# Expert output rows written to DRAM as 64 rows of 4 KB by two VectorE operations, in place of 128 half rows of 2 KB by one

## The chip, the cores and the metric

The kernel runs on one core of a Trainium2 chip. The metric is the device time of one launch in microseconds, the median of several runs.

## The reference, cut to what matters

One step of a hybrid trunk layer on 640 tokens (512 latent, 128 context) of width D = 1024, all in float32: attention of two kinds, an output projection, and then the mixture of experts around which the change lies. Each token picks one of 4 groups and, inside it, 2 of 8 experts; an expert is a SwiGLU of hidden width 256:

```
for e in range(N_EXPERTS):                       # 32
    hdn = jax.nn.silu(t @ expert_w_gate[e]) * (t @ expert_w_up[e])
    y = y + combine[:, e:e + 1] * (hdn @ expert_w_down[e]).astype(jnp.float32)
...
x = x + g2 * y
y_out = rmsnorm(x, final_norm_w)
```

`g2` is a row of 1024 factors, one for latent and one for context tokens. 640 tokens with 2 picks make 1280 rows of 1024 values that the experts produce.

## The kernel before, in words

Attention, the projections and the router fill the first 536 us or so. Then each expert gets one block of up to 64 slots (`SLOTS`), 32 blocks in all; more blocks would be run in a loop if an expert had over 64 picks, and with these inputs there are none. Slots without a token have a row number beyond the table, and the indirect DMAs skip them.

For expert e the engines do this (n = e % 2 is the buffer):

- SP (SyncE) loads the weights of expert e + 7 into one of 7 places: gate and up, 1 MB each (L526, L527), once the matmuls of gate and up of expert e are over (`gu_filled`), and down, 1 MB (L530), once those of down are (`y_filled`).
- POOL (GpSimd) gathers the token rows of an expert, five experts ahead, by an indirect DMA (L738) from `hn_dram`: 64 rows of 4 KB. A copy (L733) takes the column of row numbers first.
- PE (TensorE) turns the tokens (L1842, 8 transposes) and does gate and up (L1851, 32 matmuls), then the transposition of the hidden values (L1859), then down (L1867, 8 matmuls). The order on PE is written out: gate_up(e+1), turn_tokens(e+2), down(e), turn_hidden(e+1). The down product has 64 slots by 1024 columns. It is kept in one PSUM bank `bank[4 + n]` as 128 partitions by 512 columns: partitions 0 to 63 hold columns 0 to 511 of the 64 slots, partitions 64 to 127 hold columns 512 to 1023.
- ACT (ScalarE) drains the turned tokens (L988) and does the silu (L994).
- DVE (VectorE) runs, in this order, hidden(e+1) (L1449), expert_rows(e) (L1470), hidden_columns(e+1) (L1455), row_factors(e+1) (L1463). `expert_rows` multiplies the down product by the slot's weight and by the factors g2 and writes the result to `yb[n]` in SBUF. `hidden_columns` makes the operand that down(e+1) waits for (`hidT_ready`).
- POOL then scatters `yb[n]` to the DRAM table `ys_dram` (L747), again behind a copy of the row numbers (L744), once `expert_rows(e)` has signalled `y_ready`. The copy waits for it on POOL in program order, behind the gather of expert e + 5.

When all scatters have landed, SP reads the table back (L607), two picks of 4 KB for each token, and DVE adds the picks and x (L1508, L1509), forms the last norm (with ACT L1019 and POOL L780) and multiplies (L1502), and SP writes the outputs (L613).

In the kernel before, `ys_dram` has 2560 rows of 512 values. Slot s sends its two half rows from partitions s and 64 + s to the rows 4 * token + 2 * pick and the one after it. `host_constants` holds the numbers for that (`C_SCA`, `C_OUT`), and L1415 compares with 4 * 512 to tell which slots hold context tokens.

Of the kernel before, what the change touches and what calls it, by code (L numbers as in the profile page):

```python
# [5 lines left out]
P = 128  # L6
D = 1024
KC = D // P
N_LAT = 512
N_CTX = 128  # L10
T = N_LAT + N_CTX
TILES = T // P
# [11 lines left out]
SLOTS = 64  # L24
MAX_OVER = 19
BLOCKS = NE + MAX_OVER
NOWHERE = 65536
# [27 lines left out]
C_SCA = C_GAT + 2 * TILES  # L55
C_OUT = C_SCA + 2 * TILES
# [7 lines left out]
F32 = mybir.dt.float32  # L64
I32 = mybir.dt.int32
U32 = mybir.dt.uint32
ALU = mybir.AluOpType
# [112 lines left out]
def build(nc, inp, outs):  # L180
# [10 lines left out]
    with ExitStack() as ctx:  # L191
# [7 lines left out]
        mod_raw = nc.dram_tensor("mod_sums", (2, 4 * D), F32).ap()  # L199
        mod_dram = nc.dram_tensor("mod_rows", (2, 6 * D), F32).ap()  # L200
        hn_dram = nc.dram_tensor("hn_rows", (T, D), F32).ap()
        ys_dram = nc.dram_tensor("pick_rows", (2 * T * 2, 512), F32).ap()
        x2_dram = nc.dram_tensor("x2_rows", (T, D), F32).ap()


# [5 lines left out]
        G = sb("attention", [P, 5 * 4 * T])  # L211
# [17 lines left out]
        sidx = sb("slot_rows", [P, BLOCKS], I32)  # L229
        sidxc = [sb(f"slot_rows_now{n}", [P, 1], I32) for n in range(2)]  # L230
# [3 lines left out]
        ctxslot = sb("slot_is_context", [P, BLOCKS])  # L234
# [76 lines left out]
        g2s = [A[:, 9 * UNIT + n * 512:9 * UNIT + (n + 1) * 512] for n in range(2)]  # L311
# [4 lines left out]
        exgu = [v[:, 0:2 * UNIT].rearrange("p (a k f) -> p a k f", a=2, k=KC) for v in exb]  # L316
        xg = [G[0:SLOTS, n * D:(n + 1) * D] for n in range(TOKS)]
        xte = [G[:, 3 * D + n * 512:3 * D + (n + 1) * 512].rearrange("p (k s) -> p k s", k=KC) for n in range(2)]
        yb = [G[:, 4 * D + n * 512:4 * D + (n + 1) * 512] for n in range(2)]
        e0 = 5 * 4 * T - 6 * P  # L320
        sil = [G[:, e0 + n * P:e0 + (n + 1) * P] for n in range(2)]
        hid = [G[:, e0 + (2 + n) * P:e0 + (3 + n) * P] for n in range(2)]
# [31 lines left out]
        bank = [ctx.enter_context(nc.psum_tensor(f"bank{n}", [P, 512], F32)) for n in range(8)]  # L354
# [10 lines left out]
        def bk(job):  # L365
            return bank[where(job)[0]]
# [37 lines left out]
        for i in range(len(IN_ITEMS)):  # L404
            n = i - LEVEL_AFTER + 1
# [22 lines left out]
        for job, block in plan_outputs():  # L428
            n = BLOCKS_OUT.index(block) if block else None
# [71 lines left out]
        hid_turned, hidT_ready, y_ready = sem("hidden_turned"), sem("hidden_turned_ready"), sem("expert_rows_ready")  # L501
        ys_written = [sem(f"expert_rows_written{n}") for n in range(2)]
        x2_written, x2_written_ctx, s_g2 = sem("x2_written"), sem("context_x2_written"), sem("g2_landed")
        ov_gu_landed, ov_dn_landed = sem("overflow_gate_up_landed"), sem("overflow_down_landed")
        idxc_set, sidxc_set = sem("slot_tokens_set"), sem("slot_rows_set")
# [12 lines left out]
        def _(sp):  # L518
# [83 lines left out]
                    load_down(e, OVER_SLOT, ov_dn_landed)  # L602
            sp.wait_ge(ys_written[0], n_over * 16 + 16 * (NE // 2))
            sp.wait_ge(ys_written[1], 16 * (NE // 2))
            picks = ys_dram.rearrange("(t r) n -> t (r n)", r=4)
            for t in range(TILES):
                sp.dma_start(yp[t], picks[t * P:(t + 1) * P, :]).then_inc(yp_landed[t], 16)  # L607
            ya = y_sample.rearrange("a t d -> (a t) d")
# [11 lines left out]
        def _(pool):  # L620
# [60 lines left out]
            for i, (name, _, w) in enumerate(IN_ITEMS):  # L681
                if name in ("rq", "rk"):
                    for c in range(2):
                        a, h = ("rq", "rk").index(name), 2 * ((i - 3) % 2) + c
                        n = 2 * (i - 3) + c
# [55 lines left out]
            def scatter_rows(e, n, col):  # L741
                pool.wait_ge(y_ready, e + 1)
                pool.sem_inc(scatters_begun, 1)
                nc.gpsimd.tensor_copy(sidxc[n][:, :], sidx[:, col]).then_inc(sidxc_set, 1)  # L744
                pool.wait_ge(sidxc_set, e + 1)
                pool.sem_inc(scatters_begun, 1)
                pool.indirect_dma_start(ys_dram[:, :], bass.IndirectOffsetOnAxis(ap=sidxc[n][:, :].bitcast(U32), axis=0), yb[n], None,  # L747
                                        bounds_check=2 * T * 2 - 1, oob_is_err=False).then_inc(ys_written[n], 16)

            nc.gpsimd.memset(none[:, :], 0.0).then_inc(none_set, 1)  # L750
            dve.wait(pool, "idx")
# [271 lines left out]
        def _(dv):  # L1023
# [7 lines left out]
            v = nc.vector  # L1031
# [89 lines left out]
            for i, (name, _, w) in enumerate(IN_ITEMS):  # L1121
                if name == "glr":
                    dv.wait_ge(s_cols, 16 * 6)
                    for d in range(2):
                        for g in range(2):
                            for part, lo, hi in (("lat", 0, N_LAT), ("ctx", N_LAT, T)):
                                job = ("z", d, g, part)
                                is_filled(dv, job)
                                ins = v.tensor_scalar(cum[:, d, g, lo:hi], bk(job)[:, 0:hi - lo], gbias[:, d, g:g + 1], None, ALU.add)
# [6 lines left out]
                    for d in range(2):  # L1136
                        for g in range(2):
                            for t in range(TILES):
                                tt = slice(t * P, (t + 1) * P)
                                ins = v.tensor_tensor_scan(cum[:, d, g, tt], ones_s, lqk[:, d, g, tt], 0.0, ALU.mult, ALU.add)  # L1140
# [4 lines left out]
                if rots_after(i, 0) is not None or i in (3, 4, 5, 6):  # L1145
                    for c in range(2):
# [4 lines left out]
                        job = ("rot", *j)  # L1151
# [9 lines left out]
                n = i - LEVEL_AFTER  # L1161
# [19 lines left out]
                if i == CARRY_AFTER + 1:  # L1181
                    dv.wait_ge(s_gs0, 32)
                    for n in range(4):
                        for d in range(2):
                            job = ("gu", d, n)
# [61 lines left out]
            for job, b in plan_outputs():  # L1247
                if job[0] == "o":
                    n = BLOCKS_OUT.index(b)
# [162 lines left out]
            dve.done(v.memset(st3[:, 3:4], 0.0), "idx")  # L1412
            job = ("sidx",)
            is_filled(dv, job)
            v.tensor_scalar(ctxslot[:, :], bk(job)[:, 0:BLOCKS], float(4 * N_LAT - NOWHERE), None, ALU.is_ge)  # L1415
            drains(v.tensor_scalar(sidx[:, :], bk(job)[:, 0:BLOCKS], kiota[:, C_OUT - C_IOTA:C_OUT - C_IOTA + 1], None, ALU.add), job)
            is_drained(dv, job)
            dve.done(v.memset(st3[:, 2:3], 0.0), "sidx")
# [46 lines left out]
            def expert_rows(e, n, written, weight):  # L1465
                dv.wait_ge(factors_ready, e + 1)
                dv.wait_ge(y_filled, e + 1)
                if written is not None:
                    dv.wait_ge(ys_written[n], written)
                v.scalar_tensor_tensor(yb[n], bank[4 + n][:, :], weight, g2s[n], ALU.mult, ALU.mult).then_inc(y_ready, 1)  # L1470

            for h in range(2):
                dv.wait_ge(s_hnw[h], 16 * (3 - h))
# [430 lines left out]
def host_constants():  # L1904

    import numpy as np
    f = np.float32
    c = np.zeros((P, C_END), f)
    c[:, C_IDENT:C_IDENT + P] = np.eye(P)
    half, quarter = P // 2, P // 4  # L1910
    rot = np.zeros((P, P), f)
    for base in (0, half):
        for i in range(quarter):
            rot[base + quarter + i, base + i] = -1.0
            rot[base + i, base + quarter + i] = 1.0
    c[:, C_ROT:C_ROT + P] = rot
    freqs = f(10000.0) ** (-np.arange(quarter, dtype=f) / f(quarter))
    t = np.arange(N_LAT)
    pos = np.stack([(t // GRID_W).astype(f), (t % GRID_W).astype(f)])
    for p in range(P):  # L1920
        ang = (pos[p // half] * freqs[p % quarter]).astype(f)
        c[p, C_COS:C_COS + N_LAT] = np.cos(ang)
        c[p, C_SIN:C_SIN + N_LAT] = np.sin(ang)
    i, j = np.arange(P)[:, None], np.arange(P)[None, :]
    for n, h in enumerate(LEVELS[1:]):
        c[:, C_MASK + n * P:C_MASK + (n + 1) * P] = (i // (2 * h) == j // (2 * h)) & (i // h != j // h)
    c[:, C_MASK + 6 * P:C_MASK + 7 * P] = np.eye(P)
    c[:, C_ONES:C_ONES + P] = 1.0
    c[:, C_TRI:C_TRI + P] = i < j
    c[:, C_IOTA:C_IOTA + 64] = np.arange(64)  # L1930
    c[:, C_IOTA + 64:C_IOTA + 73] = SLOTS * np.arange(1, 10)
    c[:, C_TOK:C_TOK + TILES] = np.arange(P)[:, None] + P * np.arange(TILES)
    tok = c[:, C_TOK:C_TOK + TILES]
    for k in range(2):
        c[:, C_GAT + k * TILES:C_GAT + (k + 1) * TILES] = tok - NOWHERE
        c[:, C_SCA + k * TILES:C_SCA + (k + 1) * TILES] = 4 * tok + 2 * k - NOWHERE
    c[:, C_OUT] = NOWHERE + np.arange(P) // SLOTS
    c[:, C_POS] = np.arange(P)
    c[:, C_POS + 1] = P - 1 - np.arange(P)
    for half in range(2):  # L1940
        for a in range(2):
            c[:, C_SEL + 2 * half + a] = (np.arange(P) // 64 == half) & (np.arange(P) % 32 == a)
    c[:, C_ONE] = (np.arange(P) % 32) // 8 == 2
    rc = np.zeros((P, R_END), f)
    rel = (np.arange(STRIP)[None, :] - np.arange(P)[:, None] - (N_LAT - P)).astype(f)
    rc[:, R_RELF:R_RELF + STRIP] = np.maximum(rel, 0)
    rc[:, R_RELB:R_RELB + STRIP] = np.maximum(-rel, 0)
    rc[:, R_TF:R_TF + N_LAT] = t + 1
    rc[:, R_TB:R_TB + N_LAT] = N_LAT - t
    return c, rc  # L1950
# [26 lines left out]
```

## Time and profile before

| what | value |
|---|---|
| median of 3 runs | 839.02 us (838.27 to 839.62) |
| profiled execution, its own time | 835.24 us |
| its span, first to last instruction | 833.5 us |
| PE busy | 723.8 us (87%) |
| DVE busy | 392.8 us (47%) |
| POOL busy | 207.0 us (25%) |
| ACT busy | 155.6 us (19%) |
| mean granted TensorE clock | 0.951 |

Times of rows are microseconds from the start of the span unless marked ns. "PEld" is TensorE's weight load, "SPq" SP issuing a DMA. The DMA share is the mean busy share of the core's 16 DMA engines; it can stand a little above 1.

### The profile page before, as it was taken

What the parts mean: (1) busy time and instruction counts of PE and PEld (TensorE: products, weight loads), DVE (VectorE), ACT (ScalarE), POOL (GpSimd) and SP (SyncE); (2) the same over time, 40 slices, a digit from 0 to 9 for tenths busy, and PEclk for the clock granted to TensorE, in tenths of its full rate; (3) what the DMA queues carried; (4) which work ended last, traced back from release to release, by engine and by line L of the source; (5) the groups of instructions that cost most, each with busy time, mean ns of one, the idle gap of its engine ahead of it and who ended that gap; (6) DMA issues with size and microseconds to landing.
All of it is one profiled execution on the core that took longest, in us unless ns stands there. A gap on an engine that the chain in (4) does not pass through costs nothing.

```text
span 833.5 us, 10843 instructions
## 1 busy us (share of the span) xinstructions
PE 723.8 (87%) x4297; PEld 466.6 (56%) x4297; DVE 392.8 (47%) x782; ACT 155.6 (19%) x257; POOL 207.0 (25%) x239
## 2 busy tenths in 40 slices
PE   2999995999999999999899999889999777778730
PEld 0655453558888556577688886445554433344410
DVE  0270499687576774755825334713223212211227
ACT  1331322012323215412201111111111001001002
POOL 5100044133333101112300000124444333322213
PEclk9999998899999999999999999989999999999975
DMA  9953403413333343335139417949999999999955
GB/s 301 367 196 110 149 1 104 149 52 100 102 102 101 103 151 113 127 117 145 49 142 399 193 77 275 382 144 362 384 370 387 397 384 392 397 385 389 389 199 240
DMA packets 74307, 186.02 MB, mean 223 GB/s; under 512 B 10012, under 2 KB 47044, under 8 KB 65296
## 3 DMA queue, kind: packets, MB, share of 16 engines
q1 hardware_dynamic: 62688, 159.94, 52.0%
q0 software_dynamic: 6144, 12.83, 4.8%
q10 hardware_dynamic: 5424, 12.55, 4.0%
q8 instruction: 35, 0.57, 0.3%
q14 instruction: 16, 0.13, 0.0%
HBM read 174.48 MB, written 17.10 MB: 230 GB/s over the span
## 4 chain that ended last, share of the span: by engine, by line
PE 61%; DMA 13%; DVE 11%; SPq 8%; issue 3%; ACT 2%; POOL 2%; DVEq 0%; POOLq 0%; ACTq 0%
PE bank L1634 18%; DMA weights_x_h<-in_expert_w_up 9%; PE bank L1851 7%; PE bank L1797 7%; PE bank L1624 4%; PE bank L1867 4%; SPq L527 3%; DVE qkv_gates_tables L1114 3%; SPq L526 3%; DMA weights_x_h<-in_w_ada 2%; PE bank L1753 2%; PE bank L1662 2%; SPq L530 2%; PE bank L1744 2%; PE bank L1696 2%
## 5 line engine op out<-in xcount | busy, mean ns | idle before, releaser
L1634 PE MATMUL bank<-weights_x_h 128*128 128x128 f32 (+3 forms) x672 | 189.0, 442 | 1.4 <-DVE weights_x_h L1080 1.4
L1634 PEld LDWEIGHTS bank<-weights_x_h 128*128 128x128 f32 (+1 forms) x672 | 102.9, 190 | 88.5 <-issue 86.5
L1851 PE MATMUL bank<-qkv_gates_tables,attention 128*64 128x256 f32 x480 | 60.0, 407 | 15.2 <-DMA qkv_gates_tables<-in_expert_w_up 14.3
L1449 DVE TENSOR_TENSOR attention<-attention,bank 128x128 f32<-128x128 f32 x32 | 9.2, 288 | 134.8 <-ACT attention L994 134.8
L1624 PE MATMUL bank<-weights_x_h 128*128 128x256 f32 x320 | 70.3, 380 | 0.0
L1624 PEld LDWEIGHTS bank<-weights_x_h 128*128 128x128 f32 x320 | 60.4, 190 | 9.3 <-DVE attention L1098 0.8
L1851 PE MATMUL bank<-weights_x_h,attention 128*64 128x256 f32 x416 | 50.9, 400 | 15.0 <-DMA weights_x_h<-in_expert_w_up 15.0
L1797 PE MATMUL bank<-weights_x_h 128*128 128x256 f32 x256 | 56.2, 380 | 0.0
L1851 PEld LDWEIGHTS bank<-qkv_gates_tables,attention 128*64 128x64 f32 x480 | 35.9, 146 | 34.9 <-DMA qkv_gates_tables<-in_expert_w_up 15.8
L653 POOL TENSOR_TENSOR small<-small 128x1 f32<-128x1 f32 (+1 forms) x20 | 15.7, 785 | 153.7 <-DVE small L1035 153.7
L1470 DVE SCALAR_TENSOR_TENSOR attention<-bank,slot_weights,qkv_gates_tables 128x512 f32<-128x512 f32 x32 | 24.0, 751 | 61.7 <-PE bank L1867 61.7
L1797 PEld LDWEIGHTS bank<-weights_x_h 128*128 128x128 f32 x256 | 48.4, 190 | 6.5
L1114 DVE SCALAR_TENSOR_TENSOR qkv_gates_tables<-weights_x_h,small,qkv_gates_tables 128x256 f32<-128x256 f32 x112 | 51.1, 531 | 0.0
L1851 PEld LDWEIGHTS bank<-weights_x_h,attention 128*64 128x64 f32 x416 | 30.2, 143 | 31.9 <-DMA weights_x_h<-in_expert_w_up 16.3
L1114 DVE SCALAR_TENSOR_TENSOR weights_x_h<-weights_x_h,small 128x256 f32<-128x256 f32 x112 | 48.0, 502 | 0.0
L994 ACT ACTIVATE attention<-bank 128x128 f32<-128x128 f32 x32 | 8.9, 278 | 202.6 <-PE bank L1851 197.4
L687 POOL TENSOR_TENSOR qkv_gates_tables<-qkv_gates_tables 128x512 f32<-128x512 f32 x8 | 15.1, 1893 | 112.9 <-ACT qkv_gates_tables L882 112.9
L747 POOL DMA_INDIRECT pick_rows<-attention,slot_rows_now x32 | 32.5, 1015 | 28.1 <-POOL slot_rows_now L744 28.1
L738 POOL DMA_INDIRECT attention<-hn_rows,slot_tokens_now x32 | 31.5, 986 | 28.0 <-POOL slot_tokens_now L733 24.6
L744 POOL COPY slot_rows_now<-slot_rows 128x1 int32<-128x1 int32 x32 | 22.5, 703 | 43.7 <-DVE attention L1470 43.7
L733 POOL COPY slot_tokens_now<-slot_tokens 64x1 int32<-64x1 int32 x32 | 5.8, 182 | 101.5 <-PE bank L1842 73.9
L1662 PE MATMUL bank<-attention 64*128 64x128 f32 x320 | 21.6, 289 | 8.5 <-DVE qkv_gates_tables L1155 8.5
(286 smaller groups left out, 1009.3 us busy)
## 6 DMA issues: line engine op xcount, KB each, us to landing
weights_x_h<-in_w_ada SPq DMA_DIRECT2D x24, 1024.0 KB, 6.9
qkv_gates_tables<-in_expert_w_gate SPq DMA_DIRECT2D x15, 1024.0 KB
qkv_gates_tables<-in_expert_w_up SPq DMA_DIRECT2D x15, 1024.0 KB
qkv_gates_tables<-in_expert_w_down SPq DMA_DIRECT2D x15, 1024.0 KB, 26.5
weights_x_h<-in_w_in SPq DMA_DIRECT2D x14, 1024.0 KB, 7.5
weights_x_h<-in_expert_w_gate SPq DMA_DIRECT2D x13, 1024.0 KB
weights_x_h<-in_expert_w_up SPq DMA_DIRECT2D x13, 1024.0 KB
weights_x_h<-in_expert_w_down SPq DMA_DIRECT2D x13, 1024.0 KB
```

Source lines behind the costliest of these rows:

```text
L526: sp.dma_start(exb[b][:, 0:UNIT], ewg_v[bass.ds(e * P, P), :]).then_inc(s, 16)
L527: sp.dma_start(exb[b][:, UNIT:2 * UNIT], ewu_v[bass.ds(e * P, P), :]).then_inc(s, 16)
L738: pool.indirect_dma_start(xg[b], None, hn_dram[:, :], bass.IndirectOffsetOnAxis(ap=idxc[b][:, :].bitcast(U32), axis=0), bounds_check=T - 1 ...
L747: pool.indirect_dma_start(ys_dram[:, :], bass.IndirectOffsetOnAxis(ap=sidxc[n][:, :].bitcast(U32), axis=0), yb[n], None, bounds_check=2 * ...
L1114: ins = v.scalar_tensor_tensor(acc, w[:, k], cS[:, a, k:k + 1], acc, ALU.mult, ALU.add)
L1470: v.scalar_tensor_tensor(yb[n], bank[4 + n][:, :], weight, g2s[n], ALU.mult, ALU.mult).then_inc(y_ready, 1)
L1624: ins = mm(ps[:, 0:ITEM], hT[:, k, t * P:(t + 1) * P], wt[:, k, :], start=(k == 0), stop=(k == KC - 1))
L1634: ins = mm(ps[0:m, 0:hi - lo], wt[:, k, c * m:(c + 1) * m], hT[:, k, lo:hi], start=(k == 0), stop=(k == KC - 1))
L1662: ins = mm(halves[a][:, o:o + P], keys, lqk[pp, 0, g, tt], start=True, stop=True)
L1797: ins = mm(ps[:, 0:ITEM], hT[:, k, t * P:(t + 1) * P], wt[:, k, :], start=(k == 0), stop=(k == KC - 1))
L1851: ins = mm(bank[2 + n][j * SLOTS:(j + 1) * SLOTS, 0:2 * P], xte[n][:, k, :], exgu[b][:, :, k, j * P:(j + 1) * P], start=(k == 0), stop=(k ...
L1867: ins = mm(bank[4 + n][half * SLOTS:(half + 1) * SLOTS, :], hidT[n][:, j, :], exd[b][:, j, half * 512:(half + 1) * 512], start=(j == 0), s ...
```

## The change

The table gets 1280 rows of 1024 values. `yb[n]` becomes 64 partitions by 1024 columns: buffer 0 on partitions 0 to 63, buffer 1 on partitions 64 to 127, in the same columns. `expert_rows` becomes two operations of 64 partitions by 512 columns: one for the lower half of the PSUM bank, one for the upper, both written to the half that the buffer has; in each expert one of the two so writes to other partitions than it reads. Only the second signals `y_ready`. The copy of row numbers and the scatter have 64 rows. The bytes in the table and the way they are read back are the same. Row numbers and the limit for context slots are halved to suit.

```
-        ys_dram = nc.dram_tensor("pick_rows", (2 * T * 2, 512), F32).ap()
+        ys_dram = nc.dram_tensor("pick_rows", (2 * T, D), F32).ap()
-        yb = [G[:, 4 * D + n * 512:4 * D + (n + 1) * 512] for n in range(2)]
+        yb = [G[n * SLOTS:(n + 1) * SLOTS, 4 * D:5 * D] for n in range(2)]
-            picks = ys_dram.rearrange("(t r) n -> t (r n)", r=4)
+            picks = ys_dram.rearrange("(t r) n -> t (r n)", r=2)
             def scatter_rows(e, n, col):
                 pool.wait_ge(y_ready, e + 1)
                 pool.sem_inc(scatters_begun, 1)
-                nc.gpsimd.tensor_copy(sidxc[n][:, :], sidx[:, col]).then_inc(sidxc_set, 1)
+                rows = slice(0, SLOTS)
+                nc.gpsimd.tensor_copy(sidxc[n][rows, :], sidx[rows, col]).then_inc(sidxc_set, 1)
                 pool.wait_ge(sidxc_set, e + 1)
                 pool.sem_inc(scatters_begun, 1)
-                pool.indirect_dma_start(ys_dram[:, :], bass.IndirectOffsetOnAxis(ap=sidxc[n][:, :].bitcast(U32), axis=0), yb[n], None,
-                                        bounds_check=2 * T * 2 - 1, oob_is_err=False).then_inc(ys_written[n], 16)
+                pool.indirect_dma_start(ys_dram[:, :], bass.IndirectOffsetOnAxis(ap=sidxc[n][rows, :].bitcast(U32), axis=0), yb[n], None,
+                                        bounds_check=2 * T - 1, oob_is_err=False).then_inc(ys_written[n], 16)
-            v.tensor_scalar(ctxslot[:, :], bk(job)[:, 0:BLOCKS], float(4 * N_LAT - NOWHERE), None, ALU.is_ge)
+            v.tensor_scalar(ctxslot[:, :], bk(job)[:, 0:BLOCKS], float(2 * N_LAT - NOWHERE), None, ALU.is_ge)
-                v.scalar_tensor_tensor(yb[n], bank[4 + n][:, :], weight, g2s[n], ALU.mult, ALU.mult).then_inc(y_ready, 1)
+                for half in range(2):
+                    rows, cols = slice(half * SLOTS, (half + 1) * SLOTS), slice(half * 512, (half + 1) * 512)
+                    ins = v.scalar_tensor_tensor(yb[n][:, cols], bank[4 + n][rows, :], weight[rows, :], g2s[n][rows, :], ALU.mult, ALU.mult)
+                ins.then_inc(y_ready, 1)
-        c[:, C_SCA + k * TILES:C_SCA + (k + 1) * TILES] = 4 * tok + 2 * k - NOWHERE
-    c[:, C_OUT] = NOWHERE + np.arange(P) // SLOTS
+        c[:, C_SCA + k * TILES:C_SCA + (k + 1) * TILES] = 2 * tok + k - NOWHERE
+    c[:, C_OUT] = NOWHERE
```

## Rows read from the trace of the kernel before

**Rows 1.** The page, part 2: DMA share in tenths, 40 slices of 20.8 us
```profile
DMA  9953403413333343335139417949999999999955
```

**Rows 2.** Busy time by stretch: engine busy us (instructions), granted clock, DMA share, GB/s
```profile
565.00:636.00 71.00, 71.00 (x550) 38.05 (x547) 20.84 (x44) 9.71 (x23) 32.52 (x45) 1.00 1.02 380
638.00:785.00 147.00, 115.03 (x803) 60.27 (x803) 31.94 (x67) 13.99 (x32) 45.09 (x62) 0.93 1.02 393
791.00:804.40 13.40, 7.59 (x49) 3.49 (x49) 2.89 (x6) 0.28 (x1) 4.17 (x6) 0.94 0.28 110
...
803.00:804.00 1.00, 0.00 (x0) 0.00 (x0) 0.00 (x0) 0.00 (x0) 0.00 (x0) 0.50 0.46 172
```

**Rows 3.** Waits, 560 to 834 us: us in total, times, longest
```profile
PE bank L1851 <- DMA weights_x_h<-in_expert_w_up: 15.0, 7, 3.1
PE bank L1851 <- DMA qkv_gates_tables<-in_expert_w_up: 14.3, 7, 3.0
...
PE bank L1851 <- DMA attention<-in_expert_w_up: 4.0, 2, 3.0
```

**Rows 4.** Timeline, 568 to 573 us: start, us, engine line, [idle before]
```profile
568.38 0.75 DVE L1470 SCALAR_TENSOR_TENSOR attention<-bank,slot_weights,qkv_gates_tables 128x512 f32<-128x512 f32 x1 [1.98 <-PE bank L1867]
...
569.05 0.28 DVE L1455 COPY attention<-bank 128x128 f32<-128x128 f32 x1
569.25 0.74 DVE L1463 SCALAR_TENSOR_TENSOR qkv_gates_tables<-onorm,slot_is_context 128x512 f32<-128x512 f32 x1
...
570.92 1.03 POOL L747 DMA_INDIRECT pick_rows<-attention,slot_rows_now  x1 [0.89 <-POOL slot_rows_now L744]
...
572.70 1.94 PE L1867 MATMUL bank<-qkv_gates_tables,attention 128*64 128x512 f32 x8
...
572.84 0.18 POOL L733 COPY slot_tokens_now<-slot_tokens 64x1 int32<-64x1 int32 x1 [0.89 <-PE bank L1842]
```

**Rows 5.** The chain that ended last, from the last weights: start, us, what
```profile
765.84 25.25 DMA weights_x_h<-in_expert_w_up
791.13 3.67 PE bank L1851 x32
794.80 1.72 PE bank L1867 x8
796.52 0.26 PE bank L1859
796.78 0.90 issue
797.67 1.95 PE bank L1867 x8
799.71 0.76 DVE attention L1470
...
800.62 0.20 POOL slot_rows_now L744
...
801.67 2.62 DMA pick_rows<-attention,slot_rows_now
804.35 4.84 DMA weights_x_h<-pick_rows
```

**Rows 6.** Timeline of DVE, 796 to 798 us
```profile
796.62 0.75 DVE L1470 SCALAR_TENSOR_TENSOR attention<-bank,slot_weights,qkv_gates_tables 128x512 f32<-128x512 f32 x1 [1.18 <-PE bank L1867]
797.29 0.28 DVE L1455 COPY attention<-bank 128x128 f32<-128x128 f32 x1
```

**Rows 7.** Groups by shape: busy us, mean ns of one, idle before
```profile
L1415 DVE TENSOR_SCALAR slot_is_context<-bank 128x51 f32<-128x51 f32 x1 | 0.2, 210 | 0.9 <-PE bank L1820 0.9
...
L1410 DVE TENSOR_SCALAR slot_tokens<-bank 64x51 int32<-64x51 f32 x1 | 0.2, 202 | 0.7 <-PE bank L1814 0.7
...
L747 POOL DMA_INDIRECT pick_rows<-attention,slot_rows_now x32 | 32.5, 1015 | 28.1 <-POOL slot_rows_now L744 28.1
L738 POOL DMA_INDIRECT attention<-hn_rows,slot_tokens_now x32 | 31.5, 986 | 28.0 <-POOL slot_tokens_now L733 24.6
...
L1508 DVE TENSOR_TENSOR weights_x_h<-weights_x_h 128x1024 f32<-128x1024 f32 x3 | 3.7, 1223 | 8.9 <-DMA weights_x_h<-pick_rows 8.9
```

**Rows 8.** The page, part 3: DMA queue: packets, MB, share of 16 engines
```profile
q1 hardware_dynamic: 62688, 159.94, 52.0%
q0 software_dynamic: 6144, 12.83, 4.8%
```

## The prediction, made before the changed kernel was run

> **What bounds the kernel now.** I read the profile in four steps. First, the strip of DMA shares [rows 1]: from the 28th slice (about 562 us) to the 38th (about 790 us) the 16 DMA engines are at nine tenths or more, and only there for long. That is the expert phase. Second, the table by stretch [rows 2] splits it. From 565 to 636 us PE is busy for all 71.00 us and the DMA share is 1.02; from 638 to 785 us PE is busy for 115.03 of 147 us and the share is still 1.02. So the DMA engines are full throughout, and PE is so only at first, while it eats the seven experts that had been loaded ahead. Third, the waits [rows 3]: PE waits for the last third of the weights (up) in 16 experts, 33.3 us in all, and for no other engine in such amounts. The moment at which the last weights land is set by the sum of the DMA work. Fourth, the chain [rows 5]: it comes out of the transfer of the last up weights at 791.1 us and then runs, with nothing to cover it, over PE, DVE, PE, DVE, POOL, the last scatter and the reading back of the table to the final norm. Of this tail the DMA share is 0.28 [rows 2], so here latencies count, not bandwidth.
>
> The change therefore has two places where it can matter: the cost of a scatter on the DMA engines up to 791 us, and the operations of DVE and POOL in the tail.
>
> **DVE, one operation becomes two.** The operation of 128 x 512 takes 0.75 us [rows 4]. An operation of DVE takes its time by columns: 51 columns from a PSUM bank took 202 ns on 64 partitions and 210 ns on 128 [rows 7], so half the partitions save nothing. Each of the two new operations has 512 columns and so costs 0.75 us alone. Behind one another they overlap a little: L1455, which does not need the result of L1470, starts 0.67 us after it [rows 4, 6]. So the pair takes 0.67 + 0.75 = 1.42 us, and all that follows on DVE or waits for `y_ready` is 0.67 us later. One of the two operations writes to the other half of the partitions; no row of before shows that. Bounds: 0 extra, or as long as the 1024-column row, 1.22 us [rows 7], that is 0.47 more per expert. I take 0, as the nearest row (the same operation, not crossing) has it; a gain from 64 partitions is excluded by the pair of 51-column rows, but for the low bound I keep half of 0.75 each, which would make the change free here.
>
> *Before 791 us* the 0.67 us is covered. In the stretch where PE has no gap, hidden_columns ends at 569.33 and the next down starts at 572.70 [rows 4]: 3.4 us of slack for 0.67. On POOL the scatter ends at 571.95 and the next copy, released by PE, starts at 572.84: 0.89 us of slack [rows 4], and behind that the gathers run several experts ahead. The scatter itself is wanted back only two experts later, when its buffer is written again. SP waits for PE's semaphores, not for DVE's. So 31 times the pair costs nothing; without that cover it would be 31 x 0.67 = 21 us.
>
> *In the tail* there are two places. (a) down(31) starts at 797.67, after 0.90 us of "issue" on PE [rows 5]. What it waits for is hidden_columns(31), which ran from 797.29 to 797.57, and that stood in the queue of DVE behind expert_rows(30), from 796.62 [rows 6]. PE had finished the transposition at 796.78. So expert_rows(30) is on the path, and its second operation moves down(31) by 0.67 us. (b) expert_rows(31), at 799.71 [rows 5], is followed by the copy and the scatter: 0.67 us more. Sum +1.34 us. The factors of expert 31 (L1463) move too, to about 798.9, and are still ready before 800.4; the scatter of 30 is off POOL at about 800.8 and y_ready(31) comes at about 801.8.
>
> **POOL.** 64 row numbers in place of 128: the gather with 64 takes 986 ns, the scatter with 128 takes 1015 [rows 7], -0.03 us each, on the path once. The copy without DVE beside it takes 0.20 us for 128 partitions [rows 5] and 0.18 for 64 [rows 4]: nothing. -0.03 in the tail.
>
> **DMA, 2 KB rows become 4 KB rows.** The bytes stay: 1280 rows x 4 KB = 5.24 MB. What may go is a cost by piece. The window 803 to 804 us holds the last scatter, nearly by itself: 172 GB/s at a share of 0.46, or 172 / (16 x 0.46) = 23.4 GB/s for a busy engine. The saturated stretch has 393 / (16 x 1.02) = 24.1 [rows 2], with nearly all of it weights in long rows. So 2 KB pieces are already moved at 97% of the rate of the weights. 5.24 MB at 23.4 are 224 engine-us, at 24.1 they are 217; the difference is 7 engine-us, over 16 engines 0.4 us in all. Wider bounds come from the queues [rows 8]. q0, POOL's queue, took 4.8% x 833.5 x 16 = 640 engine-us for 12.83 MB, 49.9 ns per KB. q1 took 52.0%, 6935 engine-us for 159.94 MB, 43.4 ns per KB. The excess of q0 is 6.5 x 12.83 = 84 engine-us, 5.2 us over 16 engines. If all of it were due to the 2 KB pieces, and 30 of the 32 scatters lie before 791 us, the change could save 4.9 us. If all of it were due to the gathers having only 64 partitions, the scatters would now pay the same, and the change would cost 4.9 us. I take -0.2 us, in the middle of 0 and -0.4, since the window of the last scatter is the only row with 2 KB pieces and little else. Both ends stay for the range.
>
> **Sum.** +1.34 - 0.03 - 0.2 = +1.1 us. On the profiled execution that is 835.24 + 1.1 = 836.3 us (span 834.6). The median of the runs is 3.8 us above the profiled execution; the same 1.1 on the median gives 840.1 us, +0.13%.
>
> **A rule of the Trainium skill that speaks against the change.** The row first: all of q0 has 49.9 ns per KB against 43.4 [rows 8], with gathers into 64 partitions making 5.24 of its 12.83 MB. "SBUF — State Buffer", section "Door 1: The DMA port swizzle", says that a transfer's bandwidth depends on how many of SBUF's 16 ports its partitions reach, and that 64 partitions of one half reach 8 of them. By that rule a scatter from one half could take its packets twice as long. Where the gathers did so, q0 would show 5.24 x 86.8 + 7.59 x 43.4 = 784 engine-us, 5.9% of the span; it shows 4.8%. The trace so bears out at most a small part of it, and it is the first rival below.
>
> **Rivals.**
> 1. *Scatters from one half are slower on the DMA engines.* For it: the excess of q0, if it sits in the gathers. Against it: the excess is 15% at most of q0 and may be waiting among weights. Half of the bound, 2.4 us, with 1.3 us of the tail is +3.7: 842.7 us; the full bound gives 845.2. Chance 0.17.
> 2. *The longer rows free the DMA engines, and the kernel gets faster.* Place: the full stretch up to 791 us, where each engine-us saved brings the last weights forward. For it: the same excess, if it sits in the 2 KB pieces. Against it: 23.4 against 24.1 GB/s. It decides once it saves more than 1.3 us, i.e. 22 engine-us of the 84. At half the bound, 2.4 - 1.3 = -1.1: 837.9 us; at the full one 835.4. Chance 0.17.
> 3. *The halved operations take half the time,* so that DVE and the tail stay as they are: 839.02 - 0.2 = 838.8 us. Against it the 51-column rows. Chance 0.04.
> 4. *Crossing to the other half costs.* Each of the two places in the tail has one crossing operation, 2 x 0.47 more: 841.0 us. Chance 0.07.
>
> **How the numbers follow.** The forecast has 0.55, by itself 839.3 to 841.0. A difference of 0.2% (1.7 us) is about what a measurement of this kernel can tell from no change. Faster by more than that (under 837.3): most of it from the lower half of rival 2, 0.09, and 0.02 of scatter of the measurement: 0.11. Slower by more (over 840.7): rival 1 0.15, rival 4 0.04, and 0.13 from the forecast, which lies only 0.6 us below the bound: 0.32. Within: 0.57. The range reaches half way into both DMA rivals: 838.0 to 842.8 us.
>
> **What would show it.** Right: L1470 x64, each 0.75 us, the second starting 0.67 us after the first; the wait before down(31) grown from 0.90 to about 1.57 us; from the start of the last gate_up to the start of the last scatter 11.9 us instead of 10.5; the last weights used at 791.1 give or take 0.5; PE's waits for up weights still near 33 us. Wrong: q0's share leaves 4.8% by more than 0.1, and the start of the last gate_up moves by over 1 us (rival 1 later, rival 2 earlier); L1470's groups at 0.4 us (3); or the two operations of a pair with different durations (4).

## The result, and the profile after

The changed kernel takes 841.43 us (median of 20 runs) against 838.52 us (median of 20 runs beside them): a ratio of 1.0040 (95% interval 1.0025 to 1.0055), +3.4 us, 2.1 to 4.6. Timed a second time beside the kernel before it came to 1.0028 (1.0013 to 1.0044), +2.4 us. It is slower; the forecast was +1.1 us. Both medians lie inside the range of 838.0 to 842.8 us. The whole first interval lies past 0.2%, while the prediction gave a change of at most 0.2% the larger chance, 0.57.

The page of the changed kernel, DMA share and queues (packets, MB, share of 16 engines):

```profile
DMA  9943403413333343335149417949999999999855
...
q1 hardware_dynamic: 62688, 159.94, 51.8%
q0 software_dynamic: 6144, 12.82, 4.9%
```

The strip is that of [rows 1]; POOL's queue q0 has 4.9% where it had 4.8 [rows 8], of a span that is 0.6% longer, with the same number of packets. In the kernel before, run again, q0 also shows 4.9%, so this line decides nothing; finer sums stand at the end of the experiments.

The changed kernel by stretch, as in [rows 2]:

```profile
565.00:636.00 71.00, 71.00 (x551) 38.22 (x549) 32.02 (x57) 9.62 (x22) 24.61 (x45) 1.00 1.02 372
638.00:785.00 147.00, 113.64 (x784) 59.42 (x784) 45.27 (x80) 13.99 (x32) 35.11 (x62) 0.92 1.02 391
...
808.00:809.00 1.00, 0.00 (x0) 0.00 (x0) 0.00 (x0) 0.00 (x0) 0.00 (x0) 0.84 0.72 160
```

PE is still without a gap in the first stretch and the DMA share is still 1.02 in both; DVE has 11 and 13 us more, POOL 8 and 10 us less. The last line is the last scatter, nearly alone: 160 GB/s at a share of 0.72, which is 160 / (16 x 0.72) = 13.9 GB/s for a busy engine, where the kernel before had 172 at 0.46, 23.4 GB/s.

The waits of PE, 560 to 842 us, as in [rows 3]:

```profile
PE bank L1855 <- DMA qkv_gates_tables<-in_expert_w_up: 16.8, 8, 3.2
...
PE bank L1855 <- DMA weights_x_h<-in_expert_w_up: 12.1, 6, 3.1
...
PE bank L1855 <- DMA attention<-in_expert_w_up: 4.5, 2, 2.9
```

33.4 us in 16 experts, against 33.3 in 16. What bounds most of the loaded stretch has not changed.

The timeline of one expert there, as in [rows 4] (L1473 is the pair, L1456 hidden_columns, L1464 row_factors, L745 and L748 copy and scatter, L1871 down):

```profile
570.59 1.51 DVE L1473 SCALAR_TENSOR_TENSOR attention<-bank,slot_weights,qkv_gates_tables 64x512 f32<-64x512 f32 x2 [1.98 <-PE bank L1871]
...
572.13 0.29 DVE L1456 COPY attention<-bank 128x128 f32<-128x128 f32 x1
572.27 0.18 POOL L745 COPY slot_rows_now<-slot_rows 64x1 int32<-64x1 int32 x1 [1.59 <-DVE attention L1473]
572.46 0.75 DVE L1464 SCALAR_TENSOR_TENSOR qkv_gates_tables<-onorm,slot_is_context 128x512 f32<-128x512 f32 x1
573.34 0.93 POOL L748 DMA_INDIRECT pick_rows<-attention,slot_rows_now  x1 [0.89 <-POOL slot_rows_now L745]
...
575.04 0.18 POOL L733 COPY slot_tokens_now<-slot_tokens 64x1 int32<-64x1 int32 x1 [0.78 <-PE bank L1846]
```

The pair lasts 1.51 us, and hidden_columns starts 1.54 us after it began, not 0.67: 0.87 us later, not the 0.67 of the forecast. The reader should also see the swap behind it. In the kernel before, row_factors was running when POOL's copy began, and the copy took 0.73 us; now the copy begins first, takes 0.18, and row_factors starts 0.01 us after its end. POOL gets the 0.55 us back, and so its slack before the next copy is 0.78 us, almost what it was (0.89).

The chain from its last wait for weights on, as in [rows 5]:

```profile
751.30 27.42 DMA qkv_gates_tables<-in_expert_w_up
778.77 6.63 PE bank L1855 x32
...
794.54 3.60 PE bank L1855 x32
798.15 1.72 PE bank L1871 x8
799.86 0.26 PE bank L1863
800.12 1.78 issue
801.90 1.95 PE bank L1871 x8
...
803.93 0.74 DVE attention L1473
804.79 0.67 DVE attention L1473
...
805.62 0.19 POOL slot_rows_now L745
...
806.65 3.08 DMA pick_rows<-attention,slot_rows_now
...
809.79 4.75 DMA weights_x_h<-pick_rows
```

The gap of PE before down(31) went from 0.90 to 1.78 us; two operations stand where one stood; and the last scatter takes 3.08 us, not 2.62.

In this profile PE waits for weights last at gate_up(29), for 2.97 us. That gate_up then took 6.63 us, at a granted clock of 0.55, where the next took 3.67 at 1.00, and from there to the end of the last gate_up PE has no gap. The weights of the last gate_up, issued at 770.0 us, landed 24.3 us later, 0.2 us before PE was ready for them; in the kernel before PE waited 1.34 us for them. It is not the change that does this: in a second profile of the changed kernel (e12) PE waited 1.61 us for them.

In numbers of the two profiled executions (span 833.5 and 838.8 us, +5.3): the first reloaded weights are issued at 553.36 and 555.56 (+2.2), before any operation that was changed has run; the kernel before, profiled again, has 555.51, so these 2.2 us are not the change's. From there to the start of the last gate_up it is 237.8 and 238.9 us (+1.1). From that to the start of the last scatter, 10.54 and 12.18 us (+1.64). From that to the reading back, 2.68 and 3.14 (+0.46). The rest of the tail, 29.15 and 29.01. The tail alone so has about +2.0 us. The +1.1 us in front of it is what the theories differ on: A, the change costs latency in the tail and nothing in the loaded stretch; B, scatters out of one half also cost the full DMA engines 1 to 2 us; C, DVE's longer work lengthens the loaded stretch.

### The profile page after: what moved, and what is told of

The parts are those of the page before. It is cut to its first block, busy times and chain, and to the rows that moved or that the text cites. A ratio compares the mean times of both kernels' runs of the same rounds, so it can differ in the third digit from the quotient of the medians.

```text
span 838.8 us, 10875 instructions
## 1 busy us (share of the span) xinstructions
PE 727.4 (87%) x4297; PEld 468.2 (56%) x4297; DVE 422.5 (50%) x814; ACT 155.7 (19%) x257; POOL 186.5 (22%) x239
## 4 chain that ended last, share of the span: by engine, by line
PE 63%; DMA 16%; DVE 11%; issue 3%; ACT 2%; SPq 2%; POOL 2%; DVEq 0%; POOLq 0%; ACTq 0%
PE bank L1638 18%; PE bank L1855 9%; PE bank L1801 7%; DMA qkv_gates_tables<-in_expert_w_up 7%; DMA weights_x_h<-in_expert_w_up 6%; PE bank L1628 4%; PE bank L1871 4%; DVE qkv_gates_tables L1115 3%; DMA weights_x_h<-in_w_ada 2%; SPq L526 2%; PE bank L1666 2%; PE bank L1757 2%; PE bank L1748 2%; PE bank L1700 2%; PE bank L1578 1%
## 5 line engine op out<-in xcount | busy, mean ns | idle before, releaser
L1638 PE MATMUL bank<-weights_x_h 128*128 128x128 f32 (+3 forms) x672 | 191.2, 446 | 1.4 <-DVE weights_x_h L1081 1.4
L1473 DVE SCALAR_TENSOR_TENSOR attention<-bank,slot_weights,qkv_gates_tables 64x512 f32<-64x512 f32 x64 | 48.0, 749 | 62.0 <-PE bank L1871 61.6
L653 POOL TENSOR_TENSOR small<-small 128x1 f32<-128x1 f32 (+1 forms) x20 | 15.7, 783 | 153.1 <-DVE small L1036 153.1
L748 POOL DMA_INDIRECT pick_rows<-attention,slot_rows_now x32 | 29.5, 921 | 28.1 <-POOL slot_rows_now L745 28.1
L1871 PE MATMUL bank<-qkv_gates_tables,attention 128*64 128x512 f32 x120 | 29.0, 604 | 0.0
L1544 PE MATMUL bank<-ident 128*128 128x512 f32 x52 | 27.5, 686 | 0.5 <-DVE slot_weights L1439 0.5
```

Of the source, the lines that this page charges most:

```text
L1473: ins = v.scalar_tensor_tensor(yb[n][:, cols], bank[4 + n][rows, :], weight[rows, :], g2s[n][rows, :], ALU.mult, ALU.mult)
L1544: mm(mod_ps[:, :].rearrange("p (a c) -> p a c", a=4), ident[:, :], ident[:, :].unsqueeze(1).to_broadcast([P, 4, P]), start=True, stop=True)
L1638: ins = mm(ps[0:m, 0:hi - lo], wt[:, k, c * m:(c + 1) * m], hT[:, k, lo:hi], start=(k == 0), stop=(k == KC - 1))
L1871: ins = mm(bank[4 + n][half * SLOTS:(half + 1) * SLOTS, :], hidT[n][:, j, :], exd[b][:, j, half * 512:(half + 1) * 512], start=(j == 0), s ...
```

## The experiments

Below, "stretch" is the time from the first reloaded gate weights to the first x row read back (218.8 us before, 220.1 after), both issues of SP, read from the timelines. "Up to the last gate_up" goes 19 us further, to PE's start on the last weights.

**e1, only the split** (from the kernel before):

```
-                v.scalar_tensor_tensor(yb[n], bank[4 + n][:, :], weight, g2s[n], ALU.mult, ALU.mult).then_inc(y_ready, 1)
+                for half in range(2):
+                    rows = slice(half * SLOTS, (half + 1) * SLOTS)
+                    ins = v.scalar_tensor_tensor(yb[n][rows, :], bank[4 + n][rows, :], weight[rows, :], g2s[n][rows, :], ALU.mult, ALU.mult)
+                ins.then_inc(y_ready, 1)
```

> The kernel before with its one operation of 128 partitions made two of 64 that do not cross; layout and scatter stay (128 half rows of 2 KB). Theory A (the cost is latency in the tail, the loaded stretch is as before): the pair delays what follows by 0.87 us as in the changed kernel (or 0.67, if the missing overlap there came from crossing), in two places of the tail: from the start of the last gate_up to the start of the last scatter 12.2 us (or 11.9) instead of 10.5; the last scatter lands after 2.6 us as before; the stretch from the first reloaded gate weights (issue at 553.4) to the first x row read back (issue at 772.1) stays at 218.8 us; time +1.3 to +1.7 us. Theory B (the scatters from one half also slow the DMA engines in the loaded stretch, by 1 to 2 us): the same here, since this kernel has no such scatters. Theory C (the longer DVE work is what lengthens the loaded stretch): the stretch is 220 here, time +3.

Ratio 1.0018 (0.9995 to 1.0040). Last gate_up to last scatter 12.19 us, landing 2.68, stretch 220.7. DVE at the last two experts:

```profile
796.23 1.51 DVE L1472 SCALAR_TENSOR_TENSOR attention<-bank,slot_weights,qkv_gates_tables 64x512 f32<-64x512 f32 x2 [1.18 <-PE bank L1870]
797.77 0.29 DVE L1455 COPY attention<-bank 128x128 f32<-128x128 f32 x1
...
798.16 1.94 PE L1870 MATMUL bank<-weights_x_h,attention 128*64 128x512 f32 x8 [1.78 <-issue]
```

Without any crossing the pair delays as much as in the changed kernel, 1.54 us to the next operation, and the tail to the last scatter is the same to 0.01 us. So crossing costs nothing (the fourth rival falls), and all of the +1.64 us is the split. The stretch is 2 us longer than in the first profile of before, which spoke for C until e4, without the pair, came with the same.

**e2, only the rows** (the changed kernel with one operation of the two, the one that stays on its own partitions: 0 to 63 for even experts, 64 to 127 for odd ones):

```
-                for half in range(2):
+                for half in [n]:
```

> The changed kernel with only one of its two operations for each expert, the one that stays on its own partitions; the other half of each row is left out (old content of the buffer is scattered), so the values are not the reference's. Scatter and layout as changed. Theory A: DVE as before, from the last gate_up to the last scatter 10.5 us; the last scatter lands after 3.1 us instead of 2.6; the loaded stretch 218.8; time +0.4 us. Theory B: stretch 220 to 221; time +1.5 to +2.5. Theory C: stretch 218.8, time +0.4.

Ratio 1.0011 (0.9990 to 1.0033). Tail 10.53 us as in the kernel before, landing 3.13 us, stretch 220.5. The last scatter is late by itself, with DVE as before; its window has 164 GB/s at a share of 0.73, 14.0 GB/s for a busy engine. Half the partitions save nothing: one operation takes 0.74 to 0.76 us. What follows it depends on the half. An odd and an even expert:

```profile
567.35 0.76 DVE L1473 SCALAR_TENSOR_TENSOR attention<-bank,slot_weights,qkv_gates_tables 64x512 f32<-64x512 f32 x1 [1.98 <-PE bank L1871]
568.14 0.29 DVE L1456 COPY attention<-bank 128x128 f32<-128x128 f32 x1
...
573.71 0.74 DVE L1473 SCALAR_TENSOR_TENSOR attention<-bank,slot_weights,qkv_gates_tables 64x512 f32<-64x512 f32 x1 [1.97 <-PE bank L1871]
574.38 0.27 DVE L1456 COPY attention<-bank 128x128 f32<-128x128 f32 x1
```

Behind an operation on partitions 0 to 63 hidden_columns, which starts at partition 0, begins after 0.66 to 0.67 us in all 16 even experts; behind one on partitions 64 to 127 it begins after 0.78 to 0.79 us in all 15 odd ones that have it, when the operation is over. The overlap, about 0.1 us, is lost where the first partition changes from one operation to the next. The pair has two such changes, from 0 to 64 and back, in e1 and in the changed kernel alike, and the second of its operations starts 0.75 to 0.76 us after the first where the trace shows them apart: 1.54 us in place of 2 x 0.67. Two operations in a row on the upper half were not run.

**e3 and e4, hidden_columns first for the last pair of experts** (e3 from the changed kernel, e4 from the one before):

```
             for e in range(NE):
...
+                if e == NE - 2:
+                    hidden_columns(e + 1, (e + 1) % 2, e)
                 expert_rows(e, e % 2, 16 * (e // 2) if e >= 2 else None, wslot[:, e:e + 1])
                 if e + 1 < NE:
-                    hidden_columns(e + 1, (e + 1) % 2, e if e else None)
+                    if e < NE - 2:
+                        hidden_columns(e + 1, (e + 1) % 2, e if e else None)
```

> The changed kernel with hidden_columns(31) put ahead of expert_rows(30) on DVE, for this one expert. If the pair in front of hidden_columns is one of the two places in the tail, down(31) starts about 1.25 us earlier against the last gate_up, PE's gap before it goes from 1.78 to about 0.5 us, and from last gate_up to last scatter it is about 11.1 us instead of 12.1 (expert_rows(31) then waits for the factors): time -1.0 us against the changed kernel, so +2.0 to +2.4 against before. If that gap had another cause, nothing moves. The loaded stretch as in the changed kernel: 218.8 by theory A, 220 to 221 by B and C.

> The kernel before with the same reordering. The same rule gives -0.3 us in the tail: PE's gap before down(31) from 0.90 to about 0.55 us, last gate_up to last scatter 10.2 instead of 10.5. Loaded stretch 218.8 by all theories, a second sample of it beside e1. Time -0.3 us, not to be told from none.

```profile
798.51 0.29 DVE L1456 COPY attention<-bank 128x128 f32<-128x128 f32 x1 [1.37 <-PE bank L1866]
798.72 1.50 DVE L1473 SCALAR_TENSOR_TENSOR attention<-bank,slot_weights,qkv_gates_tables 64x512 f32<-64x512 f32 x2
798.91 1.94 PE L1874 MATMUL bank<-weights_x_h,attention 128*64 128x512 f32 x8 [0.43 <-issue]
```

That is e3's timeline: the gap before down(31) is 0.43 us, and from last gate_up to last scatter it is 11.03 us (12.18 in the changed kernel); e4 has 0.43 and 10.23 (10.54). Both are about as expected. So the pair in the queue of DVE ahead of hidden_columns(31) is the first of the two places. What is left between e3 and e4, 0.80 us, is the second, behind expert_rows(31). The times, 1.0027 (1.0007 to 1.0047) and 0.9999 (0.9982 to 1.0017), are too coarse for 0.3 or 1.1 us. The stretches, 220.6 and 220.6, are alike with either kind of scatter.

**e5 and e6, 54 more scatters in the full stretch** (e5 from the kernel before, e6 from the changed one). After `scatter_rows(e, ...)`, and with the waits that this needs:

```
+                for m in range(3 if 12 <= e < 30 else 0):
+                    n = e & 1
+                    pool.indirect_dma_start(ys_more[m][:, :], ..., yb[n], None, ...).then_inc(more_written[n], 16)
```

> The kernel before, with three more scatters of the same buffer (128 half rows of 2 KB, to tables of their own that nobody reads) for each of experts 12 to 29, in the stretch where the DMA engines are full: 54 more, against 30 there by itself. They move about 54 x 40 rows x 4 KB = 8.8 MB, some 23 us at 393 GB/s. All theories: the loaded stretch (first reloaded gate weights to first x row read back) grows from 220.6 us by 15 to 25. It is the yardstick for e6.

> The changed kernel with the same 54 more scatters, of 64 rows of 4 KB out of one half of the partitions. Theory A (no difference in the loaded stretch): the stretch is within 0.7 us of that of e5, and the time is e5's plus the 2.1 us of the tail. Theory B (a scatter out of one half costs the loaded DMA engines more, some 0.5 to 1 us for the 30 of the changed kernel): the stretch is 1 to 2 us longer than in e5, and the time 3 to 4 us above e5's. If every packet took 1.6 times as long also under load (as those of the last scatter, alone, did), 54 x 40 x 0.1 us / 16 = 13 us longer. If longer rows were cheaper: shorter than e5.

Stretch 242.7 us in e5, 22 longer than in e4 (15 to 25 expected), and 243.4 in e6, the 0.7 more that theory A allows; up to the last gate_up 266.3 and 266.5. The q0 lines of the two pages, e5 first:

```profile
q0 software_dynamic: 10464, 21.12, 7.1%
```

```profile
q0 software_dynamic: 10464, 21.11, 7.3%
```

These are 7.1% x 871.6 x 16 = 990 and 7.3% x 869.8 x 16 = 1016 engine-us: 26 more in e6 (the rounding allows 12 to 40), 1.6 us over 16 engines. Most of it lies where the load has gone: in the twelve windows of 20 us from 540 to 780 us q0's packets took 696 engine-us in e5 (7499 packets) and 700 in e6 (7506), so there only 4 are left, 0.25 us over 16 engines. Theory B as stated (1 to 2 us longer than in e5) is not borne out, nor is a gain from the longer rows. Single profiles differ in the stretch by more than the 0.7 us, as the table below shows, so the packet times weigh more here than the stretch. The times, 1.0399 (1.0361 to 1.0437) and 1.0441 (1.0405 to 1.0477), can't be used for it: in e5's profile expert_rows(31) waited 5.90 us for a surplus scatter, in e6's 2.41, so the tails differ by something that neither kernel has.

**e7, the last expert's rows on partitions 32 to 95** (from the changed kernel):

```
+                if isinstance(e, int) and e == NE - 1:
+                    for q in range(4):
+                        rows, to = slice(q * 32, q * 32 + 32), slice(32 + (q % 2) * 32, 64 + (q % 2) * 32)
+                        ins = v.scalar_tensor_tensor(G[to, (q // 2) * 512:(q // 2) * 512 + 512], bank[4 + n][rows, :], weight[rows, :], g2s[n][rows, :], ALU.mult, ALU.mult)
+                    ins.then_inc(y_ready, 1)
+                    return
...
+                pool.indirect_dma_start(..., G[32:96, 0:D] if isinstance(e, int) and e == NE - 1 else yb[n], None,
```

> The changed kernel, but for the last expert alone the 64 rows stand on partitions 32 to 95, so that the last scatter reads from both halves; DVE needs four operations of 32 partitions for it (+1.5 us from last gate_up to last scatter: 13.7 us). If the last scatter lands late in the changed kernel because all its rows stand in one half, it takes 2.6 to 2.7 us from its issue to the reading back instead of 3.13, and the DMA engines' rate per busy share in it is again near 23 GB/s instead of 13.9. If it is the 4 KB rows or the number of rows, it stays at 3.13.

The chain and a window of e7 (columns as in [rows 2]):

```profile
809.37 2.54 DMA pick_rows<-attention,slot_rows_now
```

```profile
810.50:811.50 1.00, 0.00 (x0) 0.00 (x0) 0.00 (x0) 0.00 (x0) 0.00 (x0) 0.50 0.43 172
```

2.54 us in place of 3.08, and 172 / (16 x 0.43) = 25.0 GB/s for a busy engine in place of 13.9, with the same 64 rows of 4 KB. Neither the number nor the length of the rows makes the last scatter late, but that they stand in one half; it is shown. It took 13.75 us from the last gate_up to this scatter (13.7 expected). By "SBUF — State Buffer" of the Trainium skill, section "Door 1: The DMA port swizzle", partitions 0 to 63, or 64 to 127, reach 8 of the 16 ports and partitions 32 to 95 all; the trace agrees, with 13.9 against 25.0 GB/s.

**e8, the operation split by columns** (from the kernel before: two of 128 x 256):

```
+                for half in range(2):
+                    cols = slice(half * 256, (half + 1) * 256)
+                    ins = v.scalar_tensor_tensor(yb[n][:, cols], bank[4 + n][:, cols], weight, g2s[n][:, cols], ALU.mult, ALU.mult)
+                ins.then_inc(y_ready, 1)
```

> The kernel before with its operation made two of 128 partitions x 256 columns. In e1 and in the changed kernel a pair of 64-partition operations moved what followed by 0.87 us, not 0.67. If a second operation that is not of the same partitions loses the overlap, this pair overlaps: hidden_columns starts about 0.90 us after the first of the pair. If any pair of which the second signals loses it, hidden_columns starts 1.03 to 1.05 us after it.

```profile
796.95 0.88 DVE L1472 SCALAR_TENSOR_TENSOR attention<-bank,slot_weights,qkv_gates_tables 128x256 f32<-128x256 f32 x2 [1.18 <-PE bank L1870]
797.74 0.28 DVE L1455 COPY attention<-bank 128x128 f32<-128x128 f32 x1
```

hidden_columns starts 0.79 us after the first of the pair (0.90 expected) and 0.09 us before the pair ends: the overlap is there. With the same number of operations and the same signal, the split by partitions lost it and the split by columns, where all operations start at partition 0, did not. That fits e2. A split of this operation costs 0.12 us by columns and 0.87 us by partitions.

**e9 and e10, a shorter tail** (the edit of e3 and e4, and for the last expert):

```
+                if last:
+                    pool.wait_ge(ys_written[n], 16 * (e // 2))
+                else:
+                    pool.wait_ge(y_ready, e + 1)
...
                 pool.wait_ge(sidxc_set, e + 1)
+                if last:
+                    pool.wait_ge(y_ready, e + 1)
```

> The kernel before with hidden_columns(31) ahead of expert_rows(30), as in e4, and with the last scatter's copy of row numbers made on POOL before the wait for y_ready(31) instead of behind it. From y_ready(31) to the last scatter there are 1.2 us, of which the copy and the wait for its start are 0.35; these go. From last gate_up to last scatter 9.9 us instead of 10.23 in e4 and 10.54 before; if what POOL does after the copy (0.7 us up to the start of the DMA instruction) can also be done ahead of the wait, 9.3. Time -0.6 to -1.2 us against before: likely too small to be told apart, but it is the direction in which both kernels are beaten.

> The changed kernel with the same two edits. From last gate_up to last scatter 10.7 us instead of 11.03 in e3 and 12.18 in the changed kernel, landing 3.13 us; 1.2 to 1.3 us above e9 in the tail by theory A (0.8 of the longer operations of expert 31, 0.45 of the landing), whatever the loaded stretch does.

Ratios 1.0013 (0.9998 to 1.0029) and 1.0008 (0.9989 to 1.0026). A miss: 10.27 and 11.06 us to the last scatter, no less than in e4 and e3. e9's timeline of POOL tells why:

```profile
803.76 0.99 POOL L753 DMA_INDIRECT pick_rows<-attention,slot_rows_now  x1 [0.86 <-POOL slot_rows_now L748]
804.75 0.19 POOL L748 COPY slot_rows_now<-slot_rows 128x1 int32<-128x1 int32 x1
805.83 0.98 POOL L753 DMA_INDIRECT pick_rows<-attention,slot_rows_now  x1 [0.88 <-POOL slot_rows_now L748]
```

The copy stands right behind the scatter of expert 30, which hidden_columns first has pushed later: POOL's own queue has become the last wait. No version was found that measurably beats the kernel before.

**e11 and e12, the two kernels again, unchanged.**

> The kernel before, unchanged, for a second profile beside the changed kernel's on one chip: how far its loaded stretch up to the last gate_up (237.8 us in the first profile) differs from one execution to the next. Theory A: anything from 237.8 to 239.9, as in e1, e4 and e8, which have its scatters; the tail 10.54 and 2.68 us. Theory B: below that of e12 by about 1.2.

> The changed kernel, unchanged, timed again beside the kernel before. Theory A: tail 12.18 and 3.14 us, stretch up to the last gate_up anywhere from 238.8 to 239.9 (238.9 in its first profile), ratio 1.0025 (+2.1 us), at the lower end of the first interval. Theory B: +3.4 us again, ratio 1.004.

Tails 10.54 and 2.68 us, and 12.17 and 3.14, equal to those of the first profiles within 0.01 us. Up to the last gate_up 238.0 and 239.9 us. The window of the last scatter, e11 first, then e12:

```profile
805.50:806.50 1.00, 0.00 (x0) 0.00 (x0) 0.00 (x0) 0.00 (x0) 0.00 (x0) 0.50 0.46 172
```

```profile
808.80:809.80 1.00, 0.00 (x0) 0.00 (x0) 0.00 (x0) 0.00 (x0) 0.00 (x0) 0.50 0.72 160
```

All twelve profiles without surplus scatters, up to the last gate_up:

| scatters as before | us | scatters as changed | us |
|---|---|---|---|
| before, first and again | 237.8, 238.0 | changed, first and again | 238.9, 239.9 |
| e1, e4 | 239.6, 239.9 | e2, e3 | 239.7, 239.9 |
| e8, e9 | 237.8, 240.2 | e7, e10 | 238.8, 240.6 |
| mean | 238.9 | mean | 239.6 |

The means differ by 0.8 us, while kernels with the same scatters differ by up to 2.4, e4 and e9 from the kernel before by about 2 though their edits touch only the last two experts. Sorted by the other half of the change, the six profiles with a pair on DVE (the changed kernel twice, e1, e3, e7, e10) have a mean of 239.6 and the six without one 238.9. So these times decide neither on B nor on C below 1 us.

The packet times do better on B. From 540 to 780 us, summed over windows of 20 us, q0's packets took 477 to 480 engine-us in the six profiles with scatters as before and 473 to 480 in the six with them as changed: under the full load of weights a scatter out of one half costs the engines nothing more that shows. The last two scatters, in the window from 9 to 19 us after the start of the last gate_up, took 12.5 to 12.8 engine-us as before, 20.2 to 21.1 as changed, and 15.7 in e7, where only the first of the two stands in one half. Whether the packets of the weights beside them get slower is not told apart.

## Why the prediction was right, and where it was short

- *What bounds the kernel.* Right. The share is 1.02 in both stretches and PE's waits for up weights are 33.4 us (33.3). The sign that the last weights are used at 791.1 give or take 0.5 did not come: it was 794.5, of which 2.2 us arose before any changed operation and 1.1 behind it, within the spread of kernels that share their scatters. The sign against the forecast asked for q0's share to move by over 0.1 as well, and it moved by 0.1.
- *Covered before the last weights.* Right: 0.87 us more of DVE per expert, 27 us over 31 experts, and PE still has no gap up to 636 us. The slack of POOL was the narrow one; it was kept by the shorter copy, which the prediction had not counted. The copy is shorter because it now begins ahead of row_factors, not because it has 64 row numbers: e1's has 128 and takes 0.18 us too.
- *Two places in the tail.* Right, both: e1 repeats them alone, e3 takes one away. The size was short: the term 0.67 us for each measured 0.89 (from the last gate_up to down(31)) and 0.75 (from there to the last scatter), in sum 1.64 instead of 1.34. What failed is the assumption that two operations of a pair overlap like any two neighbours: the 0.67 us was read between operations that both start at partition 0, and in the pair the first partition changes twice (e2, e8).
- *POOL.* -0.03 us expected; the instruction has 0.90 us where it had 0.99. It stands inside the 3.08 us to the landing, where it can't be told apart.
- *DMA.* The term of -0.2 us was wrong in sign. The rate of the kernel before, 23.4 GB/s, was read as the price of short pieces, while the price of the new form was that of the half: 13.9 GB/s when alone. In the tail this gave +0.46 us, a term that the sum lacked, although the first rival named its mechanism; in the full stretch, where the rival had its price of 2.4 us, q0's packets show none of it.
- *The sum.* Forecast +1.1; the tail has +1.64 + 0.46 - 0.1 = +2.0. The two timings gave +3.4 (2.1 to 4.6) and +2.4 (1.1 to 3.7). The mechanism of the forecast was right for 1.64 of the 2.0 us, and its size was about half of what came; that the change most likely stays within 0.2% was wrong by both medians. That the time fell into the range is partly luck, since the range was widened for two effects on the DMA engines in the full stretch, and neither showed there. Whether the part of the timings above 2.0 us is more than chance, or something in the loaded stretch (theory C among it), stays open.
- *The other rivals.* That longer rows speed up the DMA engines: not seen, in e6 the stretch is not shorter than in e5. That operations of 64 partitions take half the time: 0.75 us each (e2: 0.74). That crossing costs: e1, without it, is the same. So its sign, a pair with two different durations, did not come either.

## What to carry to other kernels

A trade of one instruction for two on a lightly used engine is decided in the places where nothing covers it: look through the tail for each instance of the operation and for what stands in the queue behind it, here the operand of the last matmul. A scatter out of 64 partitions in one half was slow only where it ran nearly alone, but there it counts; and the number and length of its rows were not what mattered. Read a rate, and an overlap too, from the row with the same partitions as the new form, not only from the one with the same bytes.

## What was not expected of the hardware

- Two DVE operations in a row did not overlap where the first partition changed between them. hidden_columns starts 0.67 us after the start of one operation of 128 x 512, or of 64 x 512 on partitions 0 to 63, and 0.79 us after one of 64 x 512 on partitions 64 to 127 (e2). It starts 1.54 us after the first of two of 64 x 512, one on each half, and 0.79 us after the first of two of 128 x 256. The effect lasts one operation longer: row_factors starts 0.33 us after hidden_columns where the operation before them was on the upper half, and 0.20 us after it where not (e2). Why is not shown.
- POOL's copy of one column takes 0.73 us when it begins just after row_factors of DVE and 0.18 when it begins just before it. "SBUF — State Buffer" of the Trainium skill, section "SBUF: two separate sides", has an exclusive lock of a shared port pair between GpSimd and a DVE operation with two SBUF inputs, taken by whichever starts first; the trace agrees for the one order, in which POOL loses 0.55 us. That DVE loses something in the other is not shown: row_factors starts 0.32 us after hidden_columns in e6 (at 656.24 us) also where POOL's copy begins only behind it.
- Kernels whose expert phase is the same, instruction for instruction, up to the last two experts differ by about 2 us in that phase from each other (237.8 and 238.0 us; 239.9 and 240.2). What sets this was not found. Every profile has single gate_ups at a lower granted clock (around 5 us or more for 32 matmuls in place of 3.67), in part at other experts; whether they set it was not tested.
